# An early and a late block of queries per core instead of 256 neighbouring ones, in a hybrid decoder layer on eight cores

## The chip, the cores and the metric

The kernel runs on the 8 cores of one Trainium2 chip. All cores execute the same program on different tokens. The metric is the device time in microseconds of the slowest core, in one launch. A core has five engines with a queue of instructions each: TensorE (PE, with its weight loads as PEld) multiplies matrices into the banks of PSUM; VectorE (DVE), ScalarE (ACT) and GpSimd (POOL) work on the tiles; SyncE (SP) issues the DMA transfers. Engines wait for each other by semaphores.

## The reference

One layer over 2,048 tokens of width 1,024. The parts that matter here:

```python
h = rmsnorm(x, norm_g[l])
proj = h @ w_in[l]                     # a_val a_gate a_z q k v b_z c_b c_c c_x c_z gates
u = a_val * sigmoid(a_gate)
u = causal_depthwise_conv(u, conv_a_w) + conv_a_b          # 31 taps
u = silu(layernorm(u, ln_a_g, ln_a_b)); y_a = (u * silu(a_z)) @ w_a_out
# 4 heads, two maps m of 64 columns each, causal:
p = softmax(where(kpos <= qpos, q[m] @ k[m], -inf)) for m in 0, 1
o = (p[0] - lam * p[1]) @ v; o = rmsnorm(o, subln_g) * (1 - lam_init)
y_b = (o * silu(b_z)) @ w_b_out
yc = c_b * causal_depthwise_conv(c_c * c_x, conv_c_w); y_c = (yc * silu(c_z)) @ w_c_out   # 3 taps
merged = sum of sigmoid(gate) * y over the three branches
x = x + merged @ w_o; return rmsnorm(x, final_g)
```

Everything is float32. Matmuls run as three products of high and low parts (high x high, high x low, low x high), so each operand is split: ScalarE copies out a rounded high part, VectorE or GpSimd subtracts it from the value to get the low part.

## The kernel before

Each core makes the keys and values of all 2,048 tokens for itself, and the output rows of 256 neighbouring tokens (its "own" tokens, two tiles of 128 queries). Tokens come in eight pieces of 256 ("halves", index f), the own ones in the second place, the piece before them in the first.

**First stage** (list PART1, 60 ticks): for each piece four key groups (24 matmuls of 256 columns, line 619) and two value groups (24 of 512, line 632), and between the pieces the first 12 of the projections of the own tokens (line 643, FILL says how many after which piece). Keys and values go to DRAM. Ahead of each piece VectorE scales x by its norm (line 1158), ScalarE makes the high part (850), VectorE the low part (1166). The 124 taps of the 31-tap convolution run on VectorE beside this (1247, table TAPS).

**Second stage** (slots 12 to 79, one weight tile of 512 KB each): slots to 51 project the own tokens (24 matmuls a slot), 52 to 67 mix the branches, 68 to 71 end the attention branch, 72 to 79 are the output projection (761). A tile is loaded four slots ahead into one of four raw buffers, split two slots ahead (ScalarE 835, GpSimd 1049 in four quarters, or VectorE 1129), and lies in one of three places; the third place is that of the last value weights, free when the first stage ends.

Attention runs between the projections, by a table of slots (UNIT_SLOT) and lags. A unit is 128 queries of one head against 512 keys: TensorE makes the scores of both maps (678, 680), VectorE the maximum (1266), ScalarE the exponential with sums (921). When the four units of a pair of head and tile are through, VectorE makes their common factors (1272 to 1287), ScalarE scales map 0 (933), VectorE adds map 1 (1294), TensorE turns the weights (693), ScalarE and VectorE split them (940, 1301), TensorE multiplies by the values (713, 715). Then the output is normed, gated and split per pair. There are 32 units. Keys later than a core's own are masked by a table per core, since all cores run the same program.

An engine runs its queue in the order of the program text, so the order of calls in each slot's loop sets who waits behind whom.

## Time and profile before

| | |
|---|---|
| median of 3 runs | 540.9 us (538.98 to 564.55) |
| profiled execution, time | 540.25 us |
| its span, slowest core | 538.5 us (cores 535.0 to 538.5) |
| TensorE busy | 499.4 us, 93% |
| VectorE, ScalarE, GpSimd busy | 66%, 50%, 49% |
| mean granted TensorE clock | 0.987 to 0.998 |

The span is the time from the first to the last instruction of a core. "Busy" is the time in which at least one instruction of an engine was at work; matmuls overlap each other, so the distance of their starts says more than the duration of one. The granted clock is 1 at full speed. In the chain of waits each step leads back to what released it. The trace names lines of the kernel before.

### The profile page before, as it was taken

Reading aid. Unit: us, or ns where it says so; the run is one execution under the profiler, and the core shown is the slowest. Engines: PE = TensorE matmul, PEld = TensorE weight load, DVE = VectorE, ACT = ScalarE, POOL = GpSimd, SP = SyncE. Lnnn points to the kernel's source line nnn. Section 1 sums busy time; section 2 is a strip of 40 time slices with the busy share of each in tenths; the row PEclk is TensorE's granted clock in tenths of the full one; section 3 lists DMA queues with packets and bytes.
Section 4 is the critical chain, followed back from the end, with each engine's and each line's share of the span. In section 5 each row is a group of like instructions: output and inputs, shape, how many; then the busy total and the mean of one; then the engine's idle time right before and its main releaser. Section 6 shows DMA issues by size and latency. Waiting matters only on the chain.

```text
span 538.5 us, 9578 instructions; the slowest of 8 cores (535.0 to 538.5 us)
## 1 busy us (share of the span) xinstructions
PE 499.4 (93%) x3525; PEld 469.1 (87%) x3525; DVE 354.6 (66%) x745; ACT 266.8 (50%) x513; POOL 262.7 (49%) x359
## 2 busy tenths in 40 slices
PE   0899999999999999998988989899999999999994
PEld 0889899989898989897888979798989999999883
DVE  1754543676768787525594698867877797755934
ACT  3643233333322323246579747465676775634541
POOL 3630022230404040376677684956686777785550
PEclk9999999999999999999999989799999999999998
DMA  8958976757594845289977548753696373344652
GB/s 238 330 184 231 299 221 156 221 146 229 120 261 115 240 121 134 71 196 224 307 205 188 162 119 234 177 176 114 192 265 176 122 263 124 119 137 142 217 170 78
DMA packets 43070, 99.94 MB, mean 186 GB/s; under 512 B 3984, under 2 KB 20624, under 8 KB 43024
## 3 DMA queue, kind: packets, MB, share of 16 engines
q1 hardware_dynamic: 43024, 99.33, 64.7%
q8 instruction: 28, 0.46, 0.4%
q14 instruction: 18, 0.15, 0.1%
HBM read 81.49 MB, written 17.83 MB: 184 GB/s over the span
## 4 chain that ended last, share of the span: by engine, by line
PE 59%; DVE 17%; DMA 7%; ACT 6%; issue 5%; POOL 4%; SPq 2%; DVEq 0%; ACTq 0%
PE PJ L643 16%; PE PJ L632 15%; PE PJ L619 13%; PE SC L761 4%; DMA Wraw<-w_stream 3%; DVE PB L1294 3%; PE PJ L659 2%; POOL Wp L1049 2%; PE OB L713 2%; DMA PB<-x_rows 2%; DVE negm L1266 2%; PE TB L693 2%; DMA PB<-x_t 2%; DVE hT L1301 1%; PE SC L680 1%
## 5 line engine op out<-in xcount | busy, mean ns | idle before, releaser
L1049 POOL TENSOR_TENSOR Wp<-Wraw,Wp 128x256 fp32r<-128x256 f32 x208 | 157.6, 789 | 93.9 <-ACT Wp L835 93.7
L643 PE MATMUL PJ<-hT,Wp 128*128 128x256 f32 (+2 forms) x1032 | 135.2, 289 | 5.5 <-DVE hT L1200 2.2
L643 PEld LDWEIGHTS PJ<-hT,Wp 128*128 128x128 f32 x1032 | 130.5, 192 | 8.3 <-issue 6.0
L619 PE MATMUL PJ<-hT,WKV 128*128 128x256 f32 x768 | 95.9, 287 | 3.5 <-DVE hT L1166 2.9
L619 PEld LDWEIGHTS PJ<-hT,WKV 128*128 128x128 f32 x768 | 94.9, 195 | 4.4 <-POOL WKV L1049 3.3
L632 PE MATMUL PJ<-WKV,hT 128*128 128x512 f32 x384 | 89.6, 392 | 0.5 <-DVE GT L1178 0.5
L1049 POOL TENSOR_TENSOR WKV<-Wraw,WKV 128x256 fp32r<-128x256 f32 x92 | 72.2, 815 | 32.6 <-ACT WKV L835 32.6
L632 PEld LDWEIGHTS PJ<-WKV,hT 128*128 128x128 f32 x384 | 71.4, 188 | 15.3 <-DVE GT L1178 0.7
L835 ACT ACTIVATE Wp<-Wraw 128x1024 fp32r<-128x1024 f32 x57 | 60.2, 1056 | 15.2 <-PE PJ L659 6.6
L1056 POOL TENSOR_TENSOR xst<-xst,nhalf 128x1 f32<-128x1 f32 x16 | 9.4, 588 | 109.2 <-DVE xst L1136 109.2
L921 ACT ACTIVATE PB<-SC,negm 128x512 f32<-128x512 f32 (+1 forms) x64 | 42.4, 669 | 24.2 <-DVE negm L1266 24.2
L1247 DVE SCALAR_TENSOR_TENSOR ACCS<-UA,col,ACCS 128x256 f32<-128x256 f32 x116 | 54.3, 526 | 0.0
L643 PE MATMUL PJ<-hT,WKV 128*128 128x256 f32 (+1 forms) x408 | 52.7, 286 | 0.0
L643 PEld LDWEIGHTS PJ<-hT,WKV 128*128 128x128 f32 x408 | 50.6, 193 | 0.5
L858 ACT ACTIVATE GT<-PJ 128x256 fp32r<-128x256 f32 x32 | 12.2, 382 | 70.8 <-PE PJ L619 70.7
L1266 DVE TENSOR_REDUCE negm<-SC 128x2 f32<-128x1024 f32 (+1 forms) x32 | 38.0, 1187 | 10.6 <-PE SC L680 10.1
L862 ACT ACTIVATE PB<-PJ 128x512 fp32r<-128x512 f32 x16 | 9.6, 598 | 62.0 <-PE PJ L632 62.0
L1178 DVE TENSOR_TENSOR PB<-PJ,PB 128x512 fp32r<-128x512 f32 x16 | 11.1, 691 | 34.4 <-ACT PB L862 34.4
L1294 DVE SCALAR_TENSOR_TENSOR PB<-PB,sc 128x512 f32<-128x512 f32 (+1 forms) x32 | 31.7, 1030 | 0.0
L1301 DVE TENSOR_TENSOR hT<-TB,hT 128x512 fp32r<-128x512 f32 x32 | 21.9, 683 | 13.5 <-ACT hT L940 13.1
L835 ACT ACTIVATE WKV<-Wraw 128x1024 fp32r<-128x1024 f32 x27 | 28.3, 1055 | 4.6 <-DMA Wraw<-w_stream 2.0
L1178 DVE TENSOR_TENSOR GT<-PJ,GT 128x256 fp32r<-128x256 f32 x32 | 13.5, 421 | 25.9 <-ACT GT L858 25.8
(154 smaller groups left out, 721.3 us busy)
## 6 DMA issues: line engine op xcount, KB each, us to landing
Wraw<-w_stream SPq DMA_DIRECT2D x84, 512.0 KB, 6.0
PB<-x_rows SPq DMA_DIRECT2D x16, 512.0 KB, 9.2
PB<-x_t SPq DMA_DIRECT2D x16, 512.0 KB, 10.8
keys<-GT SPq DMA_DIRECT2D x64, 128.0 KB, 3.2
values<-PB SPq DMA_DIRECT2D x16, 512.0 KB, 5.3
WKV<-keys SPq DMA_DIRECT2D x16, 512.0 KB, 10.0
WKV<-values SPq DMA_DIRECT2D x16, 512.0 KB, 9.4
PB<-x_rows SPq DMA_DIRECT2D x1, 1024.0 KB, 7.9
```

The lines of the kernel that those rows point to most:

```text
L619: mm = pe.matmul(pj(r)[:, 0:HALF], WKV[:, h, 1 if q == 2 else 0, k * P:(k + 1) * P], hT[:, 1 if q == 1 else 0, k, at:at + HALF], start=(k ...
L632: mm = pe.matmul(pj(r)[:, :], hT[:, 1 if q == 2 else 0, k, at:at + P], WKV[:, w, 1 if q == 1 else 0, k % 2 * CHUNK:(k % 2 + 1) * CHUNK], s ...
L643: mm = pe.matmul(pj(r)[:, 0:n], W[:, 1 if q == 2 else 0, k * P:(k + 1) * P], hT[:, 1 if q == 1 else 0, k, first:first + n], start=(k == 0 ...
L761: mm = pe.matmul(FIN[t][half], MT[:, ml, i, rows], W[:, wl_, half * CHUNK:(half + 1) * CHUNK], start=(i == 0 and ml == 0 and wl_ == 0), st ...
L835: act.activation(split_slot(w)[:, 0, :], raw(w), ACT.Copy).then_inc(w_hi, 1)
L921: a = act.activation(probs(n, m, j)[:, 0:w], SC[k % 2][:, m, 0:w], ACT.Exp, bias=negm[:, n % 2, j, m:m + 1], accum_out=lsum[:, n % 2, j, m ...
L1049: a = pool.tensor_tensor(split_slot(w)[:, 1, cols_], raw(w)[:, cols_], split_slot(w)[:, 0, cols_].bitcast(F32), ALU.subtract)
L1178: dve.tensor_tensor(lo.bitcast(F32R), src, hi, ALU.subtract).then_inc(pj_free[r % 2], 1)
L1247: a = dve.scalar_tensor_tensor(out=acc, in0=src, scalar=col[:, n:n + 1], in1=acc, op0=ALU.mult, op1=ALU.add)
L1266: dve.tensor_reduce(negm[:, n % 2, j, :], SC[k % 2][:, :, 0:w], AX.X, ALU.max, negate=True).then_inc(negm_ready, 1)
L1294: dve.scalar_tensor_tensor(out=probs(n, 0, j)[:, 0:w], in0=probs(n, 1, j)[:, 0:w], scalar=sc[:, n % 2, j, 1:2], in1=probs(n, 0, j)[:, 0:w] ...
L1301: dve.tensor_tensor(turned_weights(n, j, 1), turned_bank(n, j), turned_weights(n, j, 0).bitcast(F32), ALU.subtract).then_inc(at_lo, 1)
```

## The change

- **Tokens.** A core's own tokens are now one early block of 128 (block number = core) and one late block (15 minus core), from two different pieces of 256. The late one's piece comes first, the early one's second, and the three pieces after those that the core surely needs; the last three ("flex") are needed by the early queries on some cores and by the late ones on others.
- **Halo.** The 30 tokens ahead of each block, which the convolutions need, are an input of their own (60 rows), with square, norm, high and low part once, in the first piece. Projections for the convolution read two segments of 158 tokens, 316 columns instead of 288; all projections of own tokens read two pieces of 128 with a gap.
- **Units.** Per head five units of 512, 256, 512, 512 and 512 keys, 20 in all. Two sets of selected queries (QF) are made per head: early or late block, by a 0/1 mask of the core (two copies on ScalarE, two multiply-adds on VectorE). One unit works on late queries for one half of its keys and on selected ones for the other.
- **Outputs.** The late block sums in one part of the output bank, the rest in another, in three sums per head that are copied out, masked and added (o_copy, o_add). Factors, norm and gate come once per head, for both blocks.
- **Order.** FILL becomes (0, 2, 2, 2, 2, 2, 1, 1). The taps end at slot 15 instead of four ticks before the first stage's end, and layer norm starts at slot 16 instead of 12. Units stand about two slots apart. The low parts of tiles 1, 3, ... 13 go to VectorE.

```diff
-FILL = (0, 0, 2, 2, 2, 2, 2, 2)
+FILL = (0, 2, 2, 2, 2, 2, 1, 1)
...
-    return 0 <= s < POOL_TO or s % 2 == 0
+    return s % 2 == 0 or FIRST + AHEAD <= s < POOL_TO
...
+UNIT_COLS = ((0, 512), (256, 256), (512, 512), (1024, 512), (1536, 512))
+UNIT_QUERIES = (("late",), ("early",), ("late",), ("late", "flex0"), ("flex1",))
+PV_ORDER = (0, 2, 3, 4, 1)
+PV_SUMS = (("late",), ("late",), ("late", "flex0"), ("flex1",), ("early",))
...
-LAST_UNIT_SLOT = 57
+LAST_UNIT_SLOT = 55
-SCALE_LAG = 1
-COMB_LAG = 2
-TURN_LAG = 4
-PV_LAGS = (6, 6, 7, 8)
+SCALE_LAGS = (1, 2, 3, 4, 5)
+COMB_LAGS = (2, 3, 4, 5, 6)
+TURN_LAGS = (4, 5, 6, 7, 8)
+PV_LAGS = (6, 7, 8, 9, 10)
...
-CONV_TO = len(PART1) - 4
-LN_SUM_AT = FIRST
+CONV_TO = len(PART1) + 3
+LN_SUM_AT = CONV_TO - len(PART1) + FIRST + 1
...
+            sp.dma_start(halo_rows, x_halo[:, :]).then_inc(halo_in, 16)
+            sp.dma_start(halo_raw, x_halo_t[:, :, :]).then_inc(halo_turned_in, 16)
...
             def scores(k):
+                h, i = divmod(k, HEAD_UNITS)
+                first, w = UNIT_COLS[i]
...
+                if i == 3:
+                    pe.wait_ge(flex_ready, h + 1)
                 wait(pe, exp_done, k - 1)
+                names = UNIT_QUERIES[i]
+                n = w // len(names)
                 for m in range(2):
+                    for a, name in enumerate(names):
+                        out_, keys = SC[k % 2][:, m, a * n:(a + 1) * n], KM[:, m, first + a * n:first + (a + 1) * n]
+                        pe.matmul(out_, unit_queries(h, name, 0, m), keys, start=True, stop=False)
+                        mm = pe.matmul(out_, unit_queries(h, name, 1, m), keys, start=False, stop=True)
                 mm.then_inc(qk_done, 1)
...
             def times_v(h, r):
+                if r >= 3:
+                    pe.wait_ge(ob_free, PARTS_O * h + r - 1)
...
+            def late_selected(h):                       # ScalarE
+                wait(act, qk_done, HEAD_UNITS * h)
+                for x in range(FLEX):
+                    a = act.activation(QF[:, x, :, :], HQ[:, 4 * h:4 * h + 4, LATE * P:(LATE + 1) * P],
+                                       ACT.Copy, scale=wanted(x, LATE))
...
+            def early_selected(h):                      # VectorE
+                dve.wait_ge(early_left, h + 1)
+                for x in range(FLEX):
+                    a = dve.scalar_tensor_tensor(out=QF[:, x, :, :],
+                                                 in0=HQ[:, 4 * h:4 * h + 4, EARLY * P:(EARLY + 1) * P].bitcast(F32),
+                                                 scalar=wanted(x, EARLY), in1=QF[:, x, :, :].bitcast(F32),
...
+            def o_add(h, r):
+                dve.wait_ge(o_copied, PARTS_O * h + r)
+                if r == 2:
+                    dve.tensor_tensor(o_tile(LATE), o_tile(LATE), O_LATE[:, 1, :], ALU.add).then_inc(ob_free, 1)
+                dve.tensor_tensor(OPART[:, :], OPART[:, :], O_REST[:, 1, :], ALU.add).then_inc(ob_free, 1)
...
+            def halo_to_full():
+                dve.wait_ge(halo_turned_in, 16)
+                for k in range(KT):
+                    dve.scalar_tensor_tensor(out=halo_raw[:, k, :], in0=halo_raw[:, k, :],
+                                             scalar=col[:, COL_NG + k:COL_NG + k + 1], in1=TB[:, ROWS:ROWS + HALOS],
```

How the order of instructions moves at three places. A row names the line, the operation, output and inputs, the shape, and a count where the same form repeats. First TensorE in the second stage, where units stand between projections (SC is the bank of scores, PJ that of a projection, WKV holds the keys). Before:

```order
L643 MATMUL PJ0<-hT,WKV 128x256 x24
L678 MATMUL SC1<-WKV,hT 128x512
L680 MATMUL SC1<-WKV,hT 128x512
L678 MATMUL SC1<-WKV,hT 128x512
L680 MATMUL SC1<-WKV,hT 128x512
L643 MATMUL PJ1<-hT,Wp 128x256 x24
```

After, with the unit of selected queries (QF):

```order
L755 MATMUL SC0<-WKV,QF 128x512
L756 MATMUL SC0<-WKV,QF 128x512
L755 MATMUL SC0<-WKV,QF 128x512
L756 MATMUL SC0<-WKV,QF 128x512
L714 MATMUL PJ0<-hT,WKV 128x256 x24
L714 MATMUL PJ1<-hT,Wp 128x256 x24
L755 MATMUL SC1<-WKV,hT 128x512
```

A unit now has two projections before the next instead of one. Next VectorE in the first piece, at the last value group, where the second piece of x is scaled (PB holds x, hT its split parts). Before:

```order
L1178 TENSOR_TENSOR PB<-PJ,PB 128x4x128 [waits kv_hi]
L1158 SCALAR_TENSOR_TENSOR PB<-PB,col,TB 128x256 [waits xt_loaded1_0,x_spread_done]
L1158 SCALAR_TENSOR_TENSOR PB<-PB,col,TB 128x256 x3
L1158 SCALAR_TENSOR_TENSOR PB<-PB,col,TB 128x256 [waits xt_loaded1_1]
L1158 SCALAR_TENSOR_TENSOR PB<-PB,col,TB 128x256 x3
L1166 TENSOR_TENSOR hT<-PB,hT 128x2x256 [waits h_hi,h_full] x4
```

After (TG holds the tokens ahead of the blocks):

```order
L1286 SCALAR_TENSOR_TENSOR PB<-PB,col,TB 128x256 [waits xt_loaded1_1]
L1286 SCALAR_TENSOR_TENSOR PB<-PB,col,TB 128x256 x3
L1304 SCALAR_TENSOR_TENSOR TG<-TG,col,TB 128x60 [waits halo_turned_in]
L1304 SCALAR_TENSOR_TENSOR TG<-TG,col,TB 128x60 x7
L1318 TENSOR_TENSOR hT<-PB,hT 128x4x128 [waits h_hi,h_full] x4
L1311 TENSOR_TENSOR hT<-TG,hT 128x8x2x30 [waits halo_hi,halo_full]
```

Eight instructions stand ahead of x's low parts, one behind them. Last ScalarE at the end of the first stage (PB<-PJ takes out a value group, Wp and WKV are high parts of weight tiles, TG<-PJ the gate of a projection). Before:

```order
L835 ACTIVATE Wp<-Wraw 128x1024 [waits group_done,w_loaded3]
L862 ACTIVATE PB<-PJ 128x4x128 [waits v_stored1,group_done]
L835 ACTIVATE WKV<-Wraw 128x1024 [waits group_done,w_loaded0]
L890 ACTIVATE TG<-PJ 128x256 [waits pj_free0,group_done]
L835 ACTIVATE Wp<-Wraw 128x1024 [waits group_done,w_loaded1]
```

After:

```order
L961 ACTIVATE PB<-PJ 128x4x128 [waits v_stored0,group_done]
L920 ACTIVATE WKV<-Wraw 128x1024 [waits group_done,w_loaded0]
L961 ACTIVATE PB<-PJ 128x4x128 [waits v_stored1,group_done]
L920 ACTIVATE Wp<-Wraw 128x1024 [waits group_done,w_loaded1]
L1119 ACTIVATE lamd<-lamd 128x2 [waits lam_dot]
L989 ACTIVATE TG<-PJ 128x256 [waits pj_free1,group_done,col_in]
```

The tile in the place of the value weights (WKV) is now split ahead of taking out the last value group, with one projection behind the first stage's last group instead of two.

## Rows read from the trace of the kernel before

**Rows 1.** The page's busy times and shares of the span, with instruction counts.
```profile
PE 499.4 (93%) x3525; PEld 469.1 (87%) x3525; DVE 354.6 (66%) x745; ACT 266.8 (50%) x513; POOL 262.7 (49%) x359
```

**Rows 2.** Stretches: from:to, length, busy (count) PE, PEld, DVE, ACT, POOL; clock; DMA share.
```profile
30.00:237.00 207.00, 206.81 (x1357) 191.03 (x1357) 127.00 (x330) 66.53 (x122) 48.90 (x69) 1.00 0.67 182
237.00:270.00 33.00, 29.00 (x220) 27.17 (x219) 19.23 (x33) 20.47 (x41) 22.49 (x33) 1.00 0.92 252
270.00:496.00 226.00, 214.65 (x1662) 207.23 (x1663) 167.66 (x307) 147.78 (x303) 158.85 (x209) 0.98 0.59 170
```

**Rows 3.** Chain of waits in order of time: start, duration (us), what.
```profile
86.89 6.40 PE PJ L643 x48
...
203.12 5.75 PE PJ L643 x48
...
249.91 15.90 DMA Wraw<-w_stream
```

**Rows 4.** One stretch of 10 us in the attention, columns as in rows 2.
```profile
340.00:350.00 10.00, 7.32 (x36) 6.66 (x36) 8.10 (x15) 4.44 (x10) 9.01 (x14) 0.66 0.93 199
```

**Rows 5.** Waits of TensorE: waiting, released by, us in total, times, longest.
```profile
PE TB L693 <- DVE hT L1301: 7.0, 5, 2.7
```

**Rows 6.** Groups by line and shape: count, busy us, mean ns, idle time before.
```profile
L1266 DVE TENSOR_REDUCE negm<-SC 128x2 f32<-128x1024 f32 x28 | 34.2, 1220 | 10.5 <-PE SC L680 10.1
L713 PE MATMUL OB<-hT,WKV 128*128 128x256 f32 x124 | 30.4, 328 | 0.0
L1294 DVE SCALAR_TENSOR_TENSOR PB<-PB,sc 128x512 f32<-128x512 f32 x28 | 29.3, 1081 | 0.0
...
L678 PE MATMUL SC<-WKV,hT 128*128 128x512 f32 x56 | 24.7, 442 | 0.2 <-DMA WKV<-keys 0.2
...
L1301 DVE TENSOR_TENSOR hT<-TB,hT 128x512 fp32r<-128x512 f32 x32 | 21.9, 683 | 13.5 <-ACT hT L940 13.1
```

**Rows 7.** TensorE's timeline, two slots of attention: start, duration (us), instruction.
```profile
400.27 0.39 PE L680 MATMUL SC<-WKV,hT 128*128 128x512 f32 x1
...
400.74 0.40 PE L680 MATMUL SC<-WKV,hT 128*128 128x512 f32 x1
...
403.83 0.60 PE L693 MATMUL TB<-identf,PB 128*128 128x128 f32 x4
...
404.45 0.34 PE L680 MATMUL SC<-WKV,hT 128*128 128x384 f32 x1
...
404.97 0.28 PE L713 MATMUL OB<-hT,WKV 128*128 128x256 f32 x1
405.09 0.22 PE L715 MATMUL OB<-hT,WKV 128*128 128x128 f32 x1
405.15 0.33 PE L713 MATMUL OB<-hT,WKV 128*128 128x256 f32 x1
405.32 0.22 PE L715 MATMUL OB<-hT,WKV 128*128 128x128 f32 x1
405.38 0.33 PE L713 MATMUL OB<-hT,WKV 128*128 128x256 f32 x1
```

**Rows 8.** Timelines of VectorE and TensorE at the second piece's start.
```profile
36.76 3.21 DVE L1158 SCALAR_TENSOR_TENSOR PB<-PB,col,TB 128x256 f32<-128x256 f32 x8
39.89 2.49 DVE L1166 TENSOR_TENSOR hT<-PB,hT 128x512 fp32r<-128x512 f32 x4
...
41.00 11.67 PE L619 MATMUL PJ<-hT,WKV 128*128 128x256 f32 x96
```

**Rows 9.** GpSimd's timeline: low parts of one tile, in four quarters.
```profile
233.20 2.83 POOL L1049 TENSOR_TENSOR WKV<-Wraw,WKV 128x256 fp32r<-128x256 f32 x4 [2.61 <-ACT WKV L835]
...
277.53 3.69 POOL L1049 TENSOR_TENSOR Wp<-Wraw,Wp 128x256 fp32r<-128x256 f32 x4 [1.26 <-ACT Wp L835]
```

**Rows 10.** VectorE's timeline: the same instruction of the short convolution, twice.
```profile
317.24 0.38 DVE L1227 TENSOR_SCALAR Y<-V,col 128x256 f32<-128x256 f32 x1
...
338.19 2.04 DVE L1227 TENSOR_SCALAR Y<-V,col 128x256 f32<-128x256 f32 x1
```

More of the change, by code:

```diff
@@ L155 @@
 ZB_LAG = O_LAG + 2
+SELECT_AT = [UNIT_SLOT[HEAD_UNITS * h] + 1 for h in range(H)]
 CONV_FROM = TICK["own", 1] + 2
-CONV_TO = len(PART1) - 4
-LN_SUM_AT = FIRST
+CONV_TO = len(PART1) + 3
+LN_SUM_AT = CONV_TO - len(PART1) + FIRST + 1
 LN_MEAN_AT = LN_SUM_AT + 2
@@ L702, in times_v @@
                     pe.wait_ge(ln_scaled, 1)
-                if j == 0:
-                    wait(pe, ob_free, n)
-                    wait(pe, spread_read, n)
-                if t == 0:
-                    pe.wait_ge(v_loaded[j], 16 * (h + 1))
-                blocks = width(n, j) // P
-                for b in range(blocks):
-                    blk = 4 * j + b
-                    piece, off = H + 2 * (u % 2) + b // 2, SPARE_AT + b % 2 * P
-                    pe.matmul(O2[:, :, :], VM[:, blk, 0, :], hT[:, :, piece, off:off + P],
-                              start=(j == 0 and b == 0), stop=False)
-                    mm = pe.matmul(O2[:, 0, :], VM[:, blk, 1, :], hT[:, 0, piece, off:off + P],
-                                   start=False, stop=(j == NCHUNK - 1 and b == blocks - 1))
@@ L717, in times_v @@
[L717 to L728 removed]
+                if r == 0:
+                    wait(pe, spread_read, h)
@@ new lines, in times_v @@
+                if r >= 3:
+                    pe.wait_ge(ob_free, PARTS_O * h + r - 1)
+                if r < 4:
+                    pe.wait_ge(v_loaded[first // CHUNK], 16 * (h + 1))
+                names = PV_SUMS[r]
+                each = w // P // len(names)
+                for b in range(w // P):
+                    name, blk = names[b // each], first // P + b
+                    late = name == "late"
+                    O = O_LATE if late else O_REST
+                    begin = b % each == 0 and (r == 0 or not late)
+                    end = b % each == each - 1 and (r == 2 or not late)
+                    pe.matmul(O, VM[:, blk, 0, :], TW[:, :, u % 2, b * P:(b + 1) * P], start=begin, stop=False)
+                    mm = pe.matmul(O[:, 0, :], VM[:, blk, 1, :], TW[:, 0, u % 2, b * P:(b + 1) * P],
+                                   start=False, stop=end)
@@ L1617 @@
     r = run_bass_kernel_spmd(nc, per_core, core_ids=list(range(CORES)))
-    return np.concatenate([r.results[core]["out"] for core in range(CORES)])[None]
+    tiles = [r.results[core]["out"].reshape(NT, P, D) for core in range(CORES)]
+    return np.concatenate([t[EARLY] for t in tiles] + [t[LATE] for t in tiles[::-1]])[None]
```

670 lines of the change are left out of this document (423 added, 247 removed).

## Prediction

> **What bounds the kernel now.** I read the busy times first: TensorE is busy for 499.4 us of the 538.5 us span, no other engine for more than two thirds [rows 1]. A sum over stages with different limits proves little, so the next view is the table of stretches [rows 2]. From 30 to 237 us, where keys and values of all tokens are made, TensorE is idle for 0.2 of 207 us. From 237 to 270 us it is idle for 4.0 us while the DMA engines are at 0.92, and the chain of waits runs there through a weight tile that takes 15.90 us to land [rows 3]. From 270 to 496 us, the attention beside the remaining projections, it is idle for 11.4 us, and a mean granted clock of 0.98 costs some 4.5 us more; both come together, as in the 10 us with 7.32 us busy and a granted clock of 0.66, a mean of the two levels of 1.2 and 2.4 GHz [rows 4]. The list of waits says for whom it stands still: most for VectorE's low part of the turned weights [rows 5]. So a matmul that disappears after 270 us is worth nearly its own time, one between 237 and 270 us little, and what is added before 237 us costs in full.
>
> The sum is made against the profiled execution, 540.25 us with a span of 538.5 (1.75 lies around it); the median of the runs shown is 540.9, 0.1% off.
>
> **Attention.** Before, a head has eight units with 3,968 key columns; now five with 2,304 (512, 256, 512, 512, 512).
> - Scores: 112 matmuls of 512 columns (twice the count of [rows 6]) and 16 of 384 become 48 of 512 and 48 of 256 (per head 12 and 12: the unit with two sets of queries issues eight of 256 instead of four of 512). One of 512 starts 0.235 us after the one before it (0.47 for two [rows 7]), one of 256 takes 0.120 (5.75/48 [rows 3]), 384 lie at 0.18 by the slope between them. 29.2 us become 17.0: 12.2 less.
> - Turning: 124 blocks become 72. Four turns delay the scores behind them by 0.62 minus one spacing of 0.18, so 0.11 a block [rows 7]: 5.7 less.
> - Weights times values: 124 pairs of matmuls become 72, at 0.23 a pair [rows 6, 7]: 12.0 less.
>
> That is 29.9 us. The Trainium skill (TensorE: Matmul & The Clock Gate, Back-to-back issue gap) puts a stream of weight loads and matmuls at some 131 ns for 512 columns and 81 for 128; by that the scores save 5.5 us instead of 12.2, and the sum below is 518.7. The row has 0.235, so 12.2 stands. 2.1 us of the scores (units in slots 16 to 19: 3.5 before, 1.4 now) lie where the weight stream sets the pace and are not counted: 27.8 us count.
>
> **First stage.** Eight projections ("ag", "av") are 316 columns wide instead of 288: (6.40 - 5.75)/48/32 = 0.42 ns a column [rows 3], times 28 columns and 192 matmuls, 2.3 us, and 0.1 for two columns more in "cc" and "cx": **+2.4**, on the path.
>
> All projections now read their tokens in two pieces with a gap between. Only the products of weights and values do so before, and there a two-piece operand of 256 columns starts its successor after 0.12 us in the first pair behind the scores, as a projection's in one piece, but after 0.17 in the pairs behind it [rows 7]. The 0.17 can be weight loads: two matmuls with a load each take 0.23, and 0.115 is near what any matmul with its load takes here. I take nothing, by the 0.12; the other end is the slower rival.
>
> The tokens ahead of each block are a new input. VectorE scales them between x's scaling and x's low parts of the second piece: eight instructions on 60 columns. One of 256 columns takes 0.40 (3.21/8 [rows 8]), so eight take between 0.8 us (in proportion to the columns) and 3.2 (as if all of it were fixed); I take 1.7, nearer the proportion. The first low part ended near 40.5, when TensorE asked for it at 41.0 [rows 8]: 1.2 of the 1.7 show, and the spread of scales waits some 0.5 for one more square, clamp and power: **+1.7** (0.3 to 3.2).
>
> The last half ends with one projection of 2.9 us instead of two. ScalarE takes tile 12 (in the place of the last value weights) right after the last value group, 1.06 us, GpSimd 2.83 for the low part [rows 9], with 0.3 of hand-over 4.2 against 2.9: **+1.3** (0 to 2). The low parts of seven of tiles 1 to 13 that move to VectorE (1.2 us each) and the taps, over 49 ticks instead of 36, lie beside TensorE: VectorE is busy for 127 of 207 us there [rows 2]. Without that cover the seven would cost 8.6.
>
> **Slots 12 to 20.** Key, value and weight loads keep their slots; the weights of tiles 13 to 16 are split some 1.7 us sooner (VectorE takes 13), which frees raw buffers sooner: **-1.7** (-4 if all idle there went, 0 if the DMA engines are simply full).
>
> **After 270 us.** 27.8 less on TensorE. VectorE loses 13 us of combinations, 16 of maxima and 9 of low parts (1,081, 1,220 and 683 ns each for 512 columns [rows 6], for 12 to 14 of each), and gains eight selections of queries (as a combination each, 8.6) and nine additions of outputs a head (0.3 each, 11); the statistics of eight pairs become those of four heads. At least 18 less out of 167.7 [rows 2]. ScalarE falls likewise. GpSimd keeps its tiles: 159 of 226 us become 157 of 194, 81%. Units stand two slots apart instead of one and a third, so each maximum and exponential has longer. I let the 15.9 us of idle time and slow clock shrink to 12: **-4**; ends -11 and, if the new waits below are real, +15.
>
> Sum: 538.5 + 2.4 + 1.7 + 1.3 - 1.7 - 27.8 - 4 = 510.4, and 1.75 around it: **512 us**.
>
> **Rivals.**
> 1. *GpSimd becomes the pace between the bursts.* Turns and values stand in seven slots of ten; the others hold 2.9 to 3.8 us of TensorE work, and GpSimd's tile takes 2.83 or, beside VectorE, 3.69 [rows 9]. If nearly all cost 3.69, some 26 slots lose 0.35 each: 9 us, 521. For it: the 81%. Against: those 159 us over some 50 tiles, other work included, are 3.2 each. The Trainium skill (SBUF — State Buffer, Who interferes with whom) has GpSimd and VectorE instructions with two SBUF inputs or in a two-port mode exclude each other for whole instructions; an instruction that takes 0.38 us once and 2.04 another time [rows 10] fits that. Chance 0.12.
> 2. *New bank waits take the place of the old ones.* The products of a head's fourth and fifth piece wait until the piece before is read out of the shared half of the output bank: two copies of 0.27 on ScalarE, two additions of 0.28 on VectorE, behind what VectorE has queued (a convolution of 2.5, a maximum of 1.2, a low part of 0.7). 5.5 us against 3.3 to 4.2 of TensorE work: up to 2.2 us, eight times, 17 us: 529. Behind it stand those slots' projections. Against: the three meet in few slots. Chance 0.10.
> 3. *No gain to speak of.* A head's factors now come once, and its five pieces are turned in successive slots through one bank; each turn waits for VectorE's last low part. A slot such as 38 holds 5.9 us of VectorE work against 3.8 of TensorE; the next holds 2.2, which speaks against. If each of 20 turns waits half as long as the longest before (2.7 us [rows 5]), 27 us: 539. Chance 0.07.
> 4. *Slower.* The two-piece operand costs TensorE time. Sixty projections of 24 matmuls and the first two pieces' 192 of keys, 1,632 in all, read so; at 0.05 us each 82 us: 594. It is slower by over 2% from 25 ns a matmul. For it: the 0.17 of [rows 7]; against: the 0.12 beside it. Chance 0.04.
>
> That fewer keys are worked on than said is no rival: the order of instructions shows the counts above.
>
> **Numbers.** The first case has 0.67 and spans 501 to 520. The 8-in-10 range takes in rivals 1 and 2: **500 to 529**. Below about 2% (530 to 552) a change of this kernel is not told from none. Faster: 0.67 + 0.12 + 0.07 of rival 2 = 0.86; same: 0.03 + 0.07 = 0.10; slower 0.04.
>
> **What would show it.** The 316-column pairs at 6.97 us instead of 6.40 and the 256-column ones still at 5.75 (rival 4 if not); a gap of 1 to 2 us before the second piece's first key group; one of 1.3 before the thirteenth projection; the stretch of 226 us at 194 with TensorE busy for 187; the wait for the low part of the turned weights below its 7.0 us. Wrong would be GpSimd at the head of TensorE's waits (1), VectorE's additions there (2), or more for the turns than before (3).

## The result and the profile after

The changed kernel takes **533.8 us** (median of the comparable runs), the kernel before 539.3: a ratio of 0.989, 95% interval 0.984 to 0.994. In some executions some cores ran at a lower granted clock than the others and the time was over 1.5% longer; the medians and intervals leave these out. It is faster by about 1%, by some 6 us where 28 were forecast, and the time lies above the range of 500 to 529. It falls in the band of 530 to 552 that the prediction called the same as before, with a chance of 0.10. The profiled execution took 533.82 us, with a span of 531.0.

The busy line of its page, to be set against [rows 1]:

```profile
PE 479.0 (90%) x3338; PEld 449.1 (85%) x3338; DVE 329.3 (62%) x721; ACT 243.1 (46%) x468; POOL 238.3 (45%) x324
```

TensorE is busy for 20.4 us less, the span is 7.5 us shorter. The table of stretches says where the rest went. I cut it where the first stage ends (slot 12 starts), where slot 20 starts, and at a point 36.4 us ahead of the end, from which on both kernels do the same work. First the two later stretches of the kernel before (columns as in rows 2):

```profile
237.13:269.82 32.69, 28.69 (x218) 26.87 (x216) 19.05 (x33) 20.47 (x41) 22.18 (x33) 1.00 0.91 252
269.82:502.10 232.28, 220.67 (x1709) 213.05 (x1709) 173.31 (x315) 150.78 (x308) 162.05 (x213) 0.98 0.59 170
```

and the three of the changed one:

```profile
30.00:247.08 217.08, 211.90 (x1361) 193.40 (x1359) 129.92 (x338) 70.13 (x128) 30.54 (x45) 0.99 0.59 176
247.08:278.08 31.00, 27.55 (x207) 25.61 (x207) 26.33 (x45) 18.36 (x37) 22.00 (x28) 1.00 0.82 267
278.08:494.60 216.52, 196.48 (x1531) 192.02 (x1532) 138.88 (x274) 126.51 (x263) 156.46 (x206) 0.96 0.57 181
```

- Slot 12 starts at 247.1 instead of 237.1. Forecast were 242.5 (5.4 us of additions): **4.6 us** too late.
- Slots 12 to 20 take 31.0 us instead of 32.7, the number that was forecast.
- From slot 20 on it is 216.5 us instead of 232.3. Forecast were 27.8 us of work and 4 of idle time less, 200.5: **16.0 us** too long.

4.6 + 16.0 is the whole miss of 20.6 us of span. In the last stretch the work itself came out as forecast. Busy time without what the clock adds (its share below 1) was 220.67 x 0.98 = 216.3 and is 196.48 x 0.96 = 188.6: 27.7 us less (the clock is shown to 0.01, so this is good to about 2 us). But TensorE is idle for 20.0 us instead of 11.6 and loses 7.9 to the clock instead of 4.4: 27.9 instead of 16.0, where 12 were forecast.

The waits of the last stretch say for whom (who waits, released by: us in total, times, longest); TensorE's first:

```profile
PE TB L769 <- DVE TW L1500: 11.0, 3, 6.1
PE OB L812 <- DVE ost L1541: 2.3, 1, 2.3
PE PJ L714 <- POOL Wp L1175: 1.9, 2, 1.7
PE PJ L732 <- ACT ACCS L1004: 1.7, 1, 1.7
PE OB L805 <- ACT OT L1070: 1.3, 1, 1.3
PE PJ L714 <- ACT GT L1004: 1.2, 1, 1.2
...
DVE QF L1414 <- ACT QF L1021: 14.0, 3, 5.9
```

The turns wait 11.0 us instead of 7.0 [rows 5], and in three waits instead of five. The last line is new: VectorE stands still for 14.0 us, in three waits too, until ScalarE has written its part of the selected queries. The timeline of ScalarE, VectorE, GpSimd and TensorE around the longest wait (start, duration, instruction, in brackets the idle time before it and its releaser) shows how one becomes the other:

```profile
355.73 1.05 ACT L920 ACTIVATE WKV<-Wraw 128x1024 fp32r<-128x1024 f32 x1
356.68 1.32 ACT L1021 ACTIVATE QF<-hT,masks 128x512 fp32r<-128x512 f32 x2
358.04 1.90 DVE L1414 SCALAR_TENSOR_TENSOR QF<-hT,masks,QF 128x512 fp32r<-128x512 f32 x2 [4.61 <-ACT QF L1021]
359.35 2.81 POOL L1234 TENSOR_TENSOR WKV<-UC,WKV 128x1024 fp32r<-128x1024 f32 x1
359.86 2.86 DVE L1491 SCALAR_TENSOR_TENSOR PB<-PB,sc 128x512 f32<-128x512 f32 x1
...
363.49 1.69 DVE L1382 SCALAR_TENSOR_TENSOR Y<-V,col,Y 128x256 f32<-128x256 f32 x2
...
366.68 0.68 DVE L1500 TENSOR_TENSOR TW<-TB,TW 128x512 fp32r<-128x512 f32 x1
...
367.50 1.09 PE L769 MATMUL TB<-identf,PB 128*128 128x128 f32 x4 [6.13 <-DVE TW L1500]
```

and the table of stretches for the 10 us in which it falls

```profile
360.00:370.00 10.00, 3.87 (x24) 3.69 (x23) 9.78 (x14) 3.24 (x8) 8.68 (x9) 0.76 0.35 132
```

ScalarE comes to the selection only behind a weight tile's high part; VectorE had got there 4.6 us earlier and, with an in-order queue, did none of what stood behind it: a combination, a convolution, the low part for which the next turn waits. Some 2 us of the longest wait are more than this order explains: the combination at 359.86 takes 2.86 us, where one of this shape took 1.08 in the mean before [rows 6], beside GpSimd's instruction of 2.81 us on 1,024 columns; e16 below looks at such a pair. In these 10 us VectorE catches up, busy for 9.78 us, while TensorE is busy for 3.87, at a granted clock of 0.76, a mean of its two levels 1.2 and 2.4 GHz. That TensorE idles and then runs partly at the lower level is the pair of [rows 4] again.

The first stage lost most of its 4.6 us in one place that the forecast did not name, the third piece of tokens (TensorE's timeline):

```profile
43.04 11.80 PE L690 MATMUL PJ<-hT,WKV 128*128 128x256 f32 x96 [0.56 <-DVE hT L1318]
...
56.96 0.43 PE L673 MATMUL TB<-identf,xst 128*128 128x128 f32 x2 [2.12 <-DVE xst L1277]
57.15 12.96 PE L703 MATMUL PJ<-WKV,hT 128*128 128x512 f32 x48
...
88.29 11.38 PE L703 MATMUL PJ<-WKV,hT 128*128 128x512 f32 x48
99.51 7.07 PE L714 MATMUL PJ<-hT,Wp 128*128 128x316 f32 x48
106.41 3.80 PE L690 MATMUL PJ<-hT,WKV 128*128 128x256 f32 x31
...
247.08 3.16 PE L714 MATMUL PJ<-hT,WKV 128*128 128x256 f32 x24 [2.18 <-POOL WKV L1175]
```

The second row waits 2.12 us for the scales of the third piece, and the value products behind it take 12.96 us where those of the fourth piece take 11.38, the clock being lower for some of them: 3.7 us together. The chain of waits leads from there to the piece's rows, 13.56 us in transfer: the change loads the first four projection tiles (2 MB) ahead of them, the kernel before behind them.

### The profile page after: what moved, and what is told of

It is laid out like the page before. It is cut to its first block, busy times and chain, and to the rows that moved or that the text cites. A ratio compares the mean times of both kernels' runs of the same rounds, so it can differ in the third digit from the quotient of the medians.

```text
span 531.0 us, 9056 instructions; the slowest of 8 cores (525.7 to 531.0 us)
## 1 busy us (share of the span) xinstructions
PE 479.0 (90%) x3338; PEld 449.1 (85%) x3338; DVE 329.3 (62%) x721; ACT 243.1 (46%) x468; POOL 238.3 (45%) x324
## 4 chain that ended last, share of the span: by engine, by line
PE 66%; DVE 14%; ACT 6%; DMA 4%; issue 4%; POOL 3%; SPq 1%; DVEq 0%; ACTq 0%
PE PJ L714 23%; PE PJ L703 16%; PE PJ L690 13%; PE SC L846 4%; PE PJ L732 4%; DMA PB<-x_rows 3%; POOL WKV L1175 2%; PE OB L795 2%; DMA PB<-x_t 2%; PE TB L769 2%; DVE hT L1351 1%; DVE negm L1433 1%; ACT WKV L920 1%; DVE PB L1491 1%; DVE ACCS L1401 1%
## 5 line engine op out<-in xcount | busy, mean ns | idle before, releaser
L1175 POOL TENSOR_TENSOR Wp<-Wraw,Wp 128x256 fp32r<-128x256 f32 x180 | 135.9, 788 | 48.5 <-ACT Wp L920 48.4
L714 PE MATMUL PJ<-hT,Wp 128*128 128x256 f32 (+2 forms) x1032 | 140.4, 294 | 4.0 <-POOL Wp L1175 2.5
L714 PEld LDWEIGHTS PJ<-hT,Wp 128*128 128x128 f32 x1032 | 135.7, 194 | 6.6 <-POOL Wp L1175 3.0
L1175 POOL TENSOR_TENSOR WKV<-Wraw,WKV 128x256 fp32r<-128x256 f32 x92 | 70.9, 801 | 60.6 <-ACT WKV L920 60.5
L703 PE MATMUL PJ<-WKV,hT 128*128 128x512 f32 x384 | 92.8, 401 | 0.3 <-DVE GT L1330 0.3
L703 PEld LDWEIGHTS PJ<-WKV,hT 128*128 128x128 f32 x384 | 72.6, 191 | 17.1 <-DVE GT L1330 0.5
L714 PE MATMUL PJ<-hT,WKV 128*128 128x256 f32 (+1 forms) x408 | 54.6, 291 | 4.2 <-POOL WKV L1175 2.4
L1034 ACT ACTIVATE PB<-SC,negm 128x512 f32<-128x512 f32 (+1 forms) x48 | 27.3, 580 | 25.4 <-DVE negm L1433 23.8
L1330 DVE TENSOR_TENSOR GT<-PJ,GT 128x256 fp32r<-128x256 f32 x32 | 13.5, 422 | 25.3 <-ACT GT L957 25.2
L732 PE MATMUL PJ<-WKV,Wp 128*128 128x256 f32 x216 | 27.7, 285 | 1.2 <-DVE CT L1603 1.2
L732 PEld LDWEIGHTS PJ<-WKV,Wp 128*128 128x128 f32 x216 | 26.4, 191 | 1.5 <-DVE CT L1603 0.9
L1286 DVE SCALAR_TENSOR_TENSOR PB<-PB,col,TB 128x256 f32<-128x256 f32 x64 | 25.9, 474 | 2.8 <-DMA PB<-x_t 2.7
```

Of the source, the lines that this page charges most:

```text
L703: mm = pe.matmul(pj(r)[:, :], hT[:, 1 if q == 2 else 0, k, at:at + P], WKV[:, w, 1 if q == 1 else 0, k % 2 * CHUNK:(k % 2 + 1) * CHUNK], s ...
L714: mm = pe.matmul(pj(r)[:, 0:NT * n], W[:, 1 if q == 2 else 0, k * P:(k + 1) * P], own_tokens(hT[:, 1 if q == 1 else 0, k, :], n), start=(k ...
L732: mm = pe.matmul(pj(r)[:, 0:ROWS], W[:, 1 if q == 2 else 0, off + k * P:off + (k + 1) * P], z[:, 1 if q == 1 else 0, k, :], start=(k == 0 ...
L1034: a = act.activation(probs(k, m)[:, cols_], SC[k % 2][:, m, cols_], ACT.Exp, bias=negm[:, h % 2, g, m:m + 1], accum_out=lsum[:, h % 2, g, ...
L1175: a = pool.tensor_tensor(split_slot(w)[:, 1, cols_], raw(w)[:, cols_], split_slot(w)[:, 0, cols_].bitcast(F32), ALU.subtract)
L1286: dve.scalar_tensor_tensor(out=x_raw(f)[:, k, :], in0=x_raw(f)[:, k, :], scalar=col[:, COL_NG + k:COL_NG + k + 1], in1=TB[:, 0:HALF], op0= ...
```

## The experiments

All compare with the kernel before, in runs on the same chip. "us" is the median of the comparable runs; the last three columns are from one profiled execution: start of slot 12, length from slot 20 to the common point, and in it idle time + loss to the clock. The clock is shown to 0.01, so that the loss is good to about 1 us, and the profiled execution lies up to 4 us from the median of its kernel, so that small differences in these columns say little. For e2 two are left out: its profiled core had a granted clock of 0.92 from slot 20 on.

| kernel | us | ratio (95%) | slot 12 | from slot 20 | idle + clock |
|---|---|---|---|---|---|
| before | 539.3 | 1 | 237.1 | 232.3 | 11.6 + 4.4 |
| changed | 533.8 | 0.989 (0.984 to 0.994) | 247.1 | 216.5 | 20.0 + 7.9 |
| e1 addition later | 528.1 | 0.980 (0.976 to 0.984) | 247.0 | 213.7 | 16.2 + 7.9 |
| e2 loads behind | 531.3 | 0.987 (0.982 to 0.992) | 242.4 | - | - |
| e3 selected once | 525.6 | 0.975 (0.972 to 0.977) | 246.3 | 207.7 | 11.9 + 5.9 |
| e4 both | 527.5 | 0.976 (0.973 to 0.979) | 243.8 | 216.4 | 17.1 + 10.0 |
| e5 norm earlier | 527.5 | 0.977 (0.975 to 0.979) | 244.0 | 209.6 | 14.8 + 5.8 |
| e6 product earlier | 525.5 | 0.972 (0.969 to 0.976) | 242.5 | 209.9 | 16.0 + 3.9 |
| e7 tile 12 on VectorE | 530.8 | 0.984 (0.981 to 0.986) | 244.6 | 216.6 | 18.5 + 7.9 |
| e9 head end later | 524.3 | 0.971 (0.969 to 0.972) | 243.2 | 211.9 | 15.8 + 5.9 |
| e10 three moves | 522.9 | 0.969 (0.967 to 0.971) | 243.0 | 210.6 | 15.0 + 3.9 |
| e11 norm two earlier | 521.5 | 0.967 (0.964 to 0.969) | 243.3 | 208.4 | 15.0 + 5.8 |
| e13 all moves | 522.8 | 0.968 (0.965 to 0.970) | 242.8 | 210.3 | 16.0 + 3.9 |
| e14 selection again | 519.5 | 0.962 (0.960 to 0.964) | 244.3 | 206.1 | 13.8 + 3.8 |
| e15 selection alone | 525.6 | 0.973 (0.970 to 0.977) | 244.9 | 209.2 | 13.5 + 5.9 |
| e16 product in parts | 521.0 | 0.964 (two runs) | 243.7 | 207.0 | 13.4 + 3.9 |
| e17 squares first | 520.0 | 0.961 (0.959 to 0.964) | 244.0 | 205.9 | 13.3 + 1.9 |

### The selection's place

**e1**, VectorE's addition two slots later:

```diff
+ADD_AT = [s + 2 for s in SELECT_AT]
...
-                if s in SELECT_AT:
-                    early_selected(SELECT_AT.index(s))
+                if s in ADD_AT:
+                    early_selected(ADD_AT.index(s))
```

> The changed kernel with one edit: VectorE adds the early block's selected queries two slots later (slots 19, 29, 39, 49); ScalarE still writes the late block's part in slots 17, 27, 37, 47. Theory (a blocked queue): in the changed kernel VectorE stands 15.7 us in four waits for ScalarE's selected queries (longest 5.9), and the combinations and low parts queued behind it come late, for which TensorE's turns stand 11.0 us (longest 6.1) and the granted clock falls to the half level around them. Then the wait for the selected queries falls below 2 us, TensorE's wait for the low part of the turned weights below 4 us, and the stretch from slot 20 to the end of attention shrinks by 10 to 15 us: 519 to 524 us against 533.8 for the changed kernel, a ratio to the kernel before near 0.965. Rival 1 (the turns are too much for VectorE in any order: five pieces in successive slots): the waits for the low part stay near 11 us and the time at 533. Rival 2 (GpSimd's pace): time at 533, and GpSimd stays or becomes the one waited for.

528.1 us, half of what I expected. The waits are as the theory has them: that for the selected queries is gone from VectorE's list, and in TensorE's the turns fall from 11.0 to 2.9:

```profile
PE PJ L715 <- POOL WKV L1176: 3.8, 2, 3.2
PE TB L770 <- DVE TW L1501: 2.9, 3, 1.9
PE PJ L715 <- POOL Wp L1176: 2.8, 2, 2.3
PE OB L813 <- DVE ost L1542: 2.4, 2, 2.1
```

But GpSimd's tiles now hold TensorE for 6.6 us instead of 2.1. Idle time fell by 3.8 us, while the turns' waits fell by 8.1.

**e3**, the selection for one head of four:

```diff
-                if s in SELECT_AT:
+                if s == SELECT_AT[0]:
                     late_selected(SELECT_AT.index(s))
...
-                if s in SELECT_AT:
+                if s == SELECT_AT[0]:
                     early_selected(SELECT_AT.index(s))
...
-                    pe.wait_ge(flex_ready, h + 1)
+                    pe.wait_ge(flex_ready, 1)
```

> The changed kernel with the queries selected for the first head alone; the other three heads multiply by the first head's selected queries, so three of four selections are left out on ScalarE and VectorE, with all their waits. It prices the selection whole. Theory (a blocked queue): about what moving the addition gives, plus 3 times 1.3 us of ScalarE and 1.9 us of VectorE that mostly lie off the path: 517 to 523 us. If it gains 5 us or more over the moved addition, the work of the selection counts and not its place. Rival (turns too much for VectorE, or GpSimd's pace): 530 to 533 us.

525.6 us, above the 517 to 523 expected and 8.2 below the changed kernel: the price of three selections with all that hangs on them. It is 2.5 us more than the moved addition gave, with intervals that just overlap. The turns wait nowhere here, which suggests that ScalarE's part in slot 27 and the addition in 29 still stood in the way of turns in e1.

**e15** moves both engines' parts behind the burst of turns, one slot ahead of their use:

```diff
-SELECT_AT = [UNIT_SLOT[HEAD_UNITS * h] + 1 for h in range(H)]
+SELECT_AT = [UNIT_SLOT[HEAD_UNITS * h] + 4 for h in range(H)]
+ADD_AT = [s + 1 for s in SELECT_AT]
...
-                if s in SELECT_AT:
-                    early_selected(SELECT_AT.index(s))
+                if s in ADD_AT:
+                    early_selected(ADD_AT.index(s))
```

> The changed kernel with one edit, the whole selection later (slots 20/21, 30/31, 40/41, 50/51). Theory (place of the selection, on both engines, against the bursts of turns): more than the addition alone gave (531.0), about what leaving three of four selections out gave (526.2): 525 to 529 us. If ScalarE's part is harmless where it is, 530 to 532 as with the addition alone.

525.6 us, as expected: as much as leaving three selections out, and with an interval (0.970 to 0.977) clear of the changed kernel's. So the selection's work costs nothing that is measured here; its place costs 8.2 us, or 1.5%, good to some 3 us, of which 7.3 show after slot 20. In this kernel's list of TensorE's waits the turns do not appear; it begins

```profile
PE PJ L715 <- POOL WKV L1176: 4.3, 2, 3.2
PE OB L813 <- DVE ost L1542: 2.2, 1, 2.2
PE PJ L715 <- POOL Wp L1176: 2.0, 1, 2.0
PE OB L806 <- ACT OT L1071: 1.9, 1, 1.9
```

### The loads of the first stage

**e2**, the loads behind the rows again:

```diff
-                if item == ("kv", 0, H):
+                if item == ("kv", 1, 1):
                     for s in range(RAW):
                         load_raw(KV_TILES + s)
```

> The changed kernel with one edit: the loads of the first four projection tiles (2 MB) stand behind the third piece's rows again, as in the kernel before, instead of ahead of them. Theory (the rows queue behind the weights in the DMA rings): the third piece's spread of scales no longer waits (2.1 us idle in the changed kernel, 0.2 before), its rows land some 11 us after they are issued instead of 13.6, and the value groups behind it run at the full granted clock (11.1 us instead of 12.7): slot 12 starts 3 to 4 us sooner than 247.1 and the time is 529 to 531 us. Rival (the third piece waits for VectorE, which now also scales the tokens ahead of the blocks): the wait stays above 1.5 us and the time at 533 to 534.

The third piece no longer waits, and its value products take 11.40 us:

```profile
53.75 0.38 PE L673 MATMUL TB<-identf,xst 128*128 128x128 f32 x2
53.89 11.40 PE L703 MATMUL PJ<-WKV,hT 128*128 128x512 f32 x48
```

Slot 12 starts at 242.4. Over all profiled executions it starts at 242.4 to 244.6 with the loads behind (twelve kernels, e12 aside, mean 243.4) and at 244.9 to 247.1 with them ahead (four, mean 246.3): 2.9 us. In the time (531.3 against 533.8) the intervals overlap; what shows is the stage.

**e4**, both edits, is the base of the kernels below.

> Both edits, the later addition and the loads behind the rows, in the changed kernel. If the two are separate causes in separate stretches their gains add: 515 to 521 us, a ratio near 0.957 to the kernel before. If the attention's stretch is bound by something else once the first stage ends sooner (the weight stream in slots 12 to 20), 2 to 4 us of it are given back there.

527.5 against 528.1 for e1, not the 515 to 521 of two gains that add. Slot 12 is 3.2 us sooner, but the stretch from slot 20 is 2.7 longer, no more than profiled executions lie from their medians. What became of the second gain is not shown.

### What is late next

From here I took the waits that e4 left one by one. Slots by number: the layer norm's steps fall in 25 (2.1 us on ScalarE) and 36 (2.4 on GpSimd); the squares and spread of a head's output factors in slots 35/36, 45/46 and so on.

**e5** puts taps and norm where they were before the change, four slots earlier:

```diff
-CONV_TO = len(PART1) + 3
+CONV_TO = len(PART1) - 4
-LN_SUM_AT = CONV_TO - len(PART1) + FIRST + 1
+LN_SUM_AT = FIRST
```

> The changed kernel with the later addition and the loads behind the rows (528.65 us), and one more part undone: the taps end and the layer norm starts four slots earlier again (at slot 12, as in the kernel before). Theory (the norm, moved by four slots, now falls on the slots in which a head ends): at slot 25 ScalarE has the norm's 2.06 us between the first head's factors and slot 26's copy-out (TensorE waits 2.5 us there); at slot 36 GpSimd has the product's low part (2.4 us) together with those of the first head's output and of a gated convolution (TensorE waits 2.0 and 3.2 us). With the norm back those three waits fall below 1 us each, and with the half clock behind them 7 to 10 us go: 518 to 522 us. Rival (GpSimd's tiles alone set the pace there, norm or not): the two waits for GpSimd stay above 1.5 us each, and the time stays above 525.

The wait of slot 26 went and those of slots 37 and 38 fell from 5.2 to 2.2, but 1.5, 2.7 and 3.4 us stand elsewhere now, and the time did not move (527.5, above 525 as the rival had it). The later norm, a part of the change that I had costed at nothing, costs nothing in sum that can be told.

**e6** moves only the product's low part (`ZA_AT = LN_SUM_AT + 18` for 20):

> The changed kernel with the later addition and the loads behind the rows (528.65 us), and only the low part of the norm's product moved, from slot 36 to slot 34, on ScalarE and GpSimd. Theory (GpSimd's collision in slot 36): the waits of 2.0 and 3.2 us for GpSimd's tiles at slots 37 and 38 go nearly whole, the 2.5 us behind ScalarE at slot 26 stays; with the clock 5 to 6 us less: 522 to 524 us. If they shrink by less than half, tiles of 3 us and more each are the pace themselves.

The 3.2 us went, the 2.0 stayed (2.2), and a new 2.5 stands before the spread of slot 36, behind the moved instruction. 525.5 instead of 527.5, within the two intervals and above the 522 to 524 expected.

**e7** gives tile 12's low part to VectorE (turns of the two engines swapped for tiles 0 to 13):

```diff
-    return s % 2 == 0 or FIRST + AHEAD <= s < POOL_TO
+    return s % 2 == (1 if s < FIRST + AHEAD else 0) or FIRST + AHEAD <= s < POOL_TO
```

> The changed kernel with the later addition and the loads behind the rows (528.65 us), and the two engines' turns swapped for tiles 0 to 13: VectorE takes the even ones, tile 12 among them, whose low part takes GpSimd 3.8 us with TensorE idle for 2.18 us. Theory: VectorE needs 0.7 to 2 us for it, the idle time before slot 12 falls from 2.18 to between 0 and 0.5 us, and the half clock behind it goes too: slot 12 2 us sooner, 525 to 527 us. If the weight stream sets slots 12 to 20, slot 20 comes less than 1 us sooner and the time does not move.

Wrong: the gap is 2.39 us instead of 2.18. VectorE now stands at the low part until 240.49; the taps behind it and then the copy-out of the last values come late, and that copy-out frees the bank that TensorE wants:

```profile
240.49 1.22 DVE L1258 TENSOR_TENSOR WKV<-Wraw,WKV 128x1024 fp32r<-128x1024 f32 x1 [5.37 <-ACT WKV L921]
241.63 2.21 DVE L1402 SCALAR_TENSOR_TENSOR ACCS<-UA,col,ACCS 128x256 f32<-128x256 f32 x3
243.76 0.68 DVE L1331 TENSOR_TENSOR PB<-PJ,PB 128x512 fp32r<-128x512 f32 x1
...
244.58 1.68 PE L715 MATMUL PJ<-hT,WKV 128*128 128x256 f32 x12 [2.39 <-DVE PB L1331]
```

It is the selection's mechanism in small: a shorter instruction on another engine, and the gap is no shorter. The time grows by 3 us; in the profiled executions slots 12 to 20 take 33.2 us for 31.4.

**e9**, squares and spread of the first three heads one slot later:

```diff
-    return [h for h in range(H) if HEAD_END[h] + lag == s]
+    return [h for h in range(H) if HEAD_END[h] + lag + (1 if lag in (OVAR_LAG, ZB_LAG) and h + 1 < H else 0) == s]
```

> The changed kernel with the later addition and the loads behind the rows (528.65 us), and for the first three heads the sums of squares and the spread of their factors one slot later. Theory (heads end every ten slots, and the output's factors come 11 slots after a head's end, in the same slot as the next head's score factors one slot after its end; VectorE does the latter first): TensorE's waits of 1.9 us for the squares and of 2.2 us for the spread factors fall below 1 us each: 524 to 527 us. Rival (those waits are made up later by something else): they go but the time stays at 528.

524.3, as expected: heads end every ten slots, so one head's output factors had met the next head's score factors on VectorE. Yet 3.7 us stand before the spread of slot 37 now, and 3.2 before a turn behind it.

**e10** is e4 with e6 and e9; **e11** is e4 with e9 and the whole norm two slots earlier (`CONV_TO = len(PART1) + 1`).

> The changed kernel with four edits together: the later addition, the loads behind the rows, the product's low part in slot 34 and the head's output factors one slot later. Theory (single collisions of what the change put into the same slots): with the factors later alone, TensorE's longest waits left are 3.7 us for the spread factors of slot 37 (GpSimd's power stands behind the product's low part there) and 3.2 us for a turn right behind it; with the product in slot 34 both fall below 1 us, and with the clock 5 to 7 us go from 524.6: 517 to 520 us. Rival (the four engines are full in these slots, and a wait that goes from one place comes back in the next): TensorE's idle time after slot 20 stays at 15 to 16 us and the time at 523 to 526.

> The same, but the whole layer norm two slots earlier (from slot 14) instead of its product alone: its 2.06 us on ScalarE then stand in slot 23, ahead of the end of the first head, instead of 25. Theory of single collisions: also the wait of 1.8 us behind ScalarE in slot 26 goes: 515 to 519 us. Rival (full engines): 523 to 526, the waits elsewhere.

522.9 and 521.5, both above the ranges expected; idle time stays at 15.0 in both, as the rival had it. The 3.7 us before the spread grew to 5.8.

**e12** is e10 with the selection of e15. **e14** is the same kernel again: in each of e12's five runs two or four cores had a mean granted clock of 0.88 to 0.93 against 0.98 to 0.99, in the profiled one 0.81 from 30 to some 190 us, ahead of all that the edit touches, so that their median of 537 us tells nothing of it.

> As the kernel of the three moves, with the whole selection later: ScalarE's part in slots 20, 30, 40, 50 and VectorE's in 21, 31, 41, 51, one slot ahead of the scores that use it, instead of 17/19 and so on. Theory: the waits for turns in slots 28 to 30 (0.3, 0.6 and 1.9 us), which were absent where three of four selections were left out, fall below 1 us in sum, and the price of the selection that is left (the kernel with one selection was 2.5 us below the one with both edits) goes for the most part: 2 to 4 us less than the kernel of the three moves. Rival: the selection is late for the scores of slot 32, TensorE waits for it there, and nothing is gained.

> The kernel with the selection behind the turns once more: in its first runs four cores were at 0.81 of the clock from 30 to 190 us, in a stage that the edit does not touch, while the other four ended at 512 to 516 us. If that came from the chip and not from the edit, all cores end at 512 to 517 now: 516 to 519 us against 523.2 without the edit. If the edit does it, the time is 534 or more again.

519.5 us (0.962, 0.960 to 0.964): 3.4 below e10, within the 2 to 4 that e12 expected, and just above the 516 to 519 of its own.

**e13** is e11 with the selection of e15, and TensorE spreads the factors of the first two heads behind the slot's projection:

```diff
                 for h in heads_at(s, ZB_LAG):
-                    spread_o(h)
+                    if s >= MIX_AT:
+                        spread_o(h)
                 if s < MIX_AT:
                     own_group(s)
+                    for h in heads_at(s, ZB_LAG):
+                        spread_o(h)
```

> The changed kernel with all that helped: loads behind the rows, norm two slots earlier, output factors one slot later, the selection in slots 20/21 and so on, and TensorE's spread of the first two heads' factors behind the slot's projection instead of ahead of it. Theory (each wait is a place in an in-order queue, and a projection of 3 us ahead of the spread covers it): the 5.8 us before the spread of slot 37 fall to below 2.8, TensorE's idle time after slot 20 falls from 15 us to 7 to 10, and the time comes to 511 to 516 us, which is what was forecast for the change itself. Rival (full engines): idle time stays at 13 to 15 us and the time at 519 to 522.

522.8: just above the rival's 519 to 522, and slower than e14. TensorE no longer waits before the spread of slot 37. But GpSimd waits for the same sums of squares (2.69 us, as in e14), the tiles of the next slots are queued behind that, and for them TensorE waits now, here and 2.39 us a slot earlier (GpSimd and TensorE):

```profile
351.29 0.70 POOL L1221 TENSOR_TENSOR ost<-ost,nhalf 128x2 f32<-128x2 f32 x1 [2.69 <-DVE ost L1541]
...
354.04 3.47 POOL L1179 TENSOR_TENSOR Wp<-Wraw,Wp 128x256 fp32r<-128x256 f32 x4
...
357.56 4.28 PE L715 MATMUL PJ<-hT,Wp 128*128 128x256 f32 x24 [3.09 <-POOL Wp L1179]
```

**e16** splits the product's low part on GpSimd in e14 into four instructions:

```diff
-                    pool.tensor_tensor(ZA[:, 1, :, :], UC[:, :, :], ZA[:, 0, :, :].bitcast(F32), ALU.subtract
-                                       ).then_inc(za_lo, 1)
+                    for h in range(H):
+                        a = pool.tensor_tensor(ZA[:, 1, h, :], UC[:, h, :], ZA[:, 0, h, :].bitcast(F32), ALU.subtract)
+                    a.then_inc(za_lo, 1)
```

and **e17** adds VectorE's reading of the sums of squares at the head of its slot, ahead of the maximum.

> The kernel with the selection behind the turns, with GpSimd's low part of the norm's product in four pieces of 256 columns instead of one of 1,024. In slot 34 a VectorE instruction on ten numbers per row (the score factors), which takes 0.24 us elsewhere, took 2.5 us beside GpSimd's one of 2.4, and the queue behind it was late for the spread factors of slot 37 (TensorE waits 5.8 us). Theory (the two exclude each other for whole instructions): with pieces VectorE gets in after 0.6 to 0.8 us, the factors come 1.5 us sooner, the wait falls to 3.5 to 4.5 us: 517.5 to 519.5 us against 520.3. Rival (the wait is VectorE's own queue in slot 36): it stays at 5 to 6 us, 520.

> The same, and VectorE reads the sums of squares first in the slot, ahead of the maximum of that slot (1.2 us and 0.9 of masks) instead of behind it. Theory (queue order): of what is left of the wait before the spread in slot 37 another 2 us go: 515.5 to 518 us. Rival: VectorE now stands for the sums of squares at the head of its queue, and maxima and low parts come later by as much: 519 to 522.

In e14 VectorE, GpSimd and TensorE read

```profile
340.21 2.40 POOL L1235 TENSOR_TENSOR WKV<-UC,WKV 128x1024 fp32r<-128x1024 f32 x1 [1.62 <-ACT WKV L1159]
340.23 2.48 DVE L1481 TENSOR_TENSOR sc<-wexp,mmin 128x10 f32<-128x10 f32 x2
...
349.00 0.69 PE L813 MATMUL OB<-identf,ost 128*128 128x128 f32 x2 [5.78 <-DVE ost L1542]
```

and in e16

```profile
343.32 2.84 POOL L1236 TENSOR_TENSOR WKV<-UC,WKV 128x256 fp32r<-128x256 f32 x4 [1.62 <-ACT WKV L1159]
343.34 0.83 DVE L1482 TENSOR_TENSOR sc<-wexp,mmin 128x10 f32<-128x10 f32 x2
...
350.48 0.64 PE L813 MATMUL OB<-identf,ost 128*128 128x128 f32 x2 [4.17 <-DVE ost L1543]
```

A VectorE instruction pair on ten numbers a row takes 2.48 us beside one GpSimd instruction of 2.40, and 0.83 beside four of 0.71: it ends just after GpSimd's current one does (342.71 and 342.61 us in e14). The Trainium skill (SBUF — State Buffer, Who interferes with whom) has the two engines share a port pair under an exclusive lock; these rows agree, with 2.48 against 0.83. At the other three heads of e14 the same pair takes 0.24, 0.75 and 1.35 us. The wait shrinks by the same 1.6 us, in e17 to 3.66. The time did not follow: 521.0 in e16 against 519.5, above its 517.5 to 519.5, and 520.0 in e17 (0.961, 0.959 to 0.964), where its rival had it and the same as e14 within the intervals.

## Why the prediction was wrong

Right, by its own steps:
- **The work of the attention.** 27.7 us less on TensorE after slot 20, good to about 2, forecast 27.8. Scores of 512 columns still follow each other at 0.23 us, those of 256 at 0.12 (seen at 276.8 and 285.1 us). By an estimate from the Trainium skill's 131 ns for 512 columns (TensorE: Matmul & The Clock Gate, Back-to-back issue gap) the scores would have saved 5.5 us instead of 12.2, and the stretch would have lost 21.0 of work, not 27.7; the row decided rightly.
- **Two pieces cost nothing.** A pair of 256-column projections takes 5.77 us in the chain of waits (188.27) against 5.75 [rows 3], so rival 4 falls. The wide ones take 6.90 (99.51 to 106.41), forecast 6.97.
- **The halo** put 0.56 us of idle time before the second piece's first key group, which starts 2.0 later than [rows 8], some 0.7 of it because the core began later (30.46 instead of 29.71): 1.3 for 1.7.
- **Slots 12 to 20**: 1.7 us less, forecast 1.7. That the number is met is in part luck: in e3, whose program is the same up to slot 27, the same stretch takes 32.5 us (246.3 to 278.8), 0.2 less than before.

Wrong:
- **"I let the 15.9 us of idle time and slow clock shrink to 12".** They grew to 27.9. The step counted the eight selections as 8.6 us of VectorE's time and set them against its savings. It did not ask what the selection waits for, and what stands behind it on VectorE. ScalarE's half comes behind a tile's high part and an exponential, and VectorE's combinations and low parts stood behind the wait. That place is worth 8.2 us (e15, with e3 beside it). So the term of -4 came out as +11.9; its upper end, +15, had been tied to other waits than these. With the place mended, idle time and clock are still 19.4 us and not 12.
- **"Key, value and weight loads keep their slots".** It was written of slots 12 to 20, and the first stage's sum has no term for loads either. Those of the first four projection tiles moved ahead of the third piece's rows. That makes slot 12 start 2.9 us later (e2 and the others, in the mean).
- **Tile 12** left a gap of 2.18 us for 1.3, just outside its range of 0 to 2: GpSimd took 3.8 us instead of 2.83 [rows 9].

Of the miss of 20.6 us of span the runs and the trace place 7.3 of the 16.0 after slot 20 (the selection's place), and 2.9 and 0.9 of the 4.6 before slot 12 (loads, tile 12); the 8.7 us left after slot 20 have no cause that a run shows.

Of the rivals, the third had the right engine, the right waiter (the turns) and the right sign (more wait than the 7.0 us before), but by another way: three long waits behind a blocked queue, not twenty short ones. The first comes up behind it: with the selection moved, GpSimd's tiles hold TensorE for 6.3 to 6.6 us (e1, e15). The second does not show: no product of weights and values appears in TensorE's list of waits.

**What stays open.** After the selection is moved (e14, e16, e17), idle time and clock are still at 15 to 18 us, about what they were before the change. Nearly each of the moves took away the wait that it was aimed at, or part of it, and another of 1 to 6 us came up within a few slots; e5, e7, e13, e16 and e17 bought no time that can be told. That the helpers' queues between them hold TensorE at about 14 us of idle time whatever its work, is what the rows suggest; no run shows a bound for it. The forecast's 512 us was not reached: the best kernels are e14 and e17, at 519.5 and 520.0, 2.6 to 2.7% below the changed kernel.

## What to carry to other kernels

An instruction that an edit adds to an in-order queue costs its wait too: look up what releases it, how far that engine runs behind at this slot, and what stands behind the new instruction for whom a bottleneck waits. Put the second half of a two-engine hand-over late, just ahead of its use, and outside the slots where others are in a burst; here that was worth 8 us of 534 at no change in work. And do not book idle time as shrinking with the bottleneck's work: here TensorE's work after slot 20 fell by some 27 us, and its idle time there, 11.6 us before, was 11.9 to 20.0 in every kernel of the table that has the figure.

## What the hardware showed that I had not expected

Beside one GpSimd instruction of 2.40 us a VectorE pair on ten numbers a row, which takes 0.24 us elsewhere in the same kernel, took 2.48; beside four of 0.71 it took 0.83. And moving a low part from GpSimd (3.8 us) to VectorE (1.22 us) made TensorE's gap longer (2.39 for 2.18), not shorter, because of what stood behind it in VectorE's queue.
